# A decoder layer on one core: down projection by two strips with groups of seven block products, and the same in gate/up unit 0

## The diff under test

Every unit now has three groups, unit 0 too, in its own order (gate chunks 3 and 4, group, gate 5 and up 3, group, up 4 and 5, group, gate 6 and 7, up 6 and 7). The sums of x blocks, made during unit 0 before, are made in the last strip of the out projection, ahead of the first pieces of unit 0. The halves are 5 and 6 units instead of 6 and 5. A down projection takes two output strips of 512 columns together, twice; two row tiles by two strips by two token blocks form a group, with two groups in the first half and three in the second. Their x sums (`d_sum`, from `ff`) are made at the start of the first pair. After a pair the `side` banks and `acc` banks are combined into `x_tok`. The core of the diff:

```diff
-HALVES = (6, N_FFN - 6)
+HALVES = (5, N_FFN - 5)
+FIRST_AT, BLOCKS_AT = (2, 8, 14), (4, 10, 16)
+DOWN_GROUPS = (2, 3)
+DOWN_AT = ((6, 12), (6, 12, 18))
...
 ScalarE, last strip of the out projection:
-                piece_highs(0, 4)
+                act.wait_ge(s_summed, 1)
+                act.activation(xs[:, 0, :, :, :], x_sum[:, :, :, :, :], ACT.Copy).then_inc(xs_high, 1)
+                piece_highs(0, 2)
+                raw_high(FIRST_AT[0])
...
+        def first_highs():
+            summed_high(FIRST_AT[0])
+            piece_high(6)
+            move_quads(act, T_FF - 1, 1)
+            piece_high(7)
+            squares(0, 3)
+            raw_high(FIRST_AT[1])
+            new_high(0, 3)
+            root(0)
+            summed_high(FIRST_AT[1])
+            piece_highs(12, 2)
+            raw_high(FIRST_AT[2])
+            summed_high(FIRST_AT[2])
+            act.wait_ge(rms_ready, 1)
+            piece_highs(18, 4)
...
 VectorE:
+        def sum_blocks(t, src, groups):
+            tiles = src[:, 0, 0:2 * groups, :].bitcast(F32), src[:, 1, 0:2 * groups, :].bitcast(F32)
+            chain.step(dve.tensor_tensor(t.rearrange("p g k b n -> p (g k) (b n)"), *tiles, ALU.add))
+            chain.step(dve.tensor_tensor(t[:, :, 1, 1, :], t[:, :, 0, 1, :], t[:, :, 1, 1, :], ALU.add))
+            chain.step(dve.tensor_tensor(t[:, :, 0, 1, :], t[:, :, 0, 0, :], t[:, :, 0, 1, :], ALU.subtract))
+            chain.step(dve.tensor_tensor(t[:, :, 0, 0, :], t[:, :, 1, 1, :], t[:, :, 0, 0, :], ALU.subtract))
+            dve.tensor_tensor(t[:, :, 1, 0, :], t[:, :, 1, 0, :], t[:, :, 0, 0, :], ALU.subtract).then_inc(s_summed, 1)
...
 VectorE, last strip of the out projection:
-                piece_lows(0, 4)
+                dve.wait_ge(xg_ready, 2 * GROUPS)
+                sum_blocks(x_sum[:, :, :, :, :], xg, GROUPS)
+                piece_lows(0, 2)
+                dve.wait_ge(xs_high, 1)
+                dve.tensor_tensor(xs[:, 1, :, :, :], x_sum[:, :, :, :, :], xs[:, 0, :, :, :].bitcast(F32), ALU.subtract).then_inc(xs_ready, 1)
+                sums_1_3(FIRST_AT[0])
+                sum_2(FIRST_AT[0])
+                sum_4(FIRST_AT[0])
+                raw_low(FIRST_AT[0])
             dve.wait_ge(chunk_used, C_OUT + OUT_DONE[n])
             new_x(0, n, (n + 1) % 2)
...
+        def first_lows():
+            summed_low(FIRST_AT[0])
+            sums_1_3(FIRST_AT[1])
+            piece_low(6)
+            sum_2(FIRST_AT[1])
+            piece_low(7)
+            sum_4(FIRST_AT[1])
+            raw_low(FIRST_AT[1])
+            new_low(0, 3)
+            row_sums(0)
+            inverse(0)
+            summed_low(FIRST_AT[1])
...
+        def strips(half, m):
+            i, n = strips_at(half, m), 2 * m
+            end = i + STRIPS[half]
+            up = end - UP_FROM
...
+            if m == 0:
+                sum_blocks(d_sum[:, 0:DOWN_GROUPS[half], :, :, :], ff, DOWN_GROUPS[half])
+                piece_lows(i + 4, 2)
+            first = i + DOWN_AT[half][0]
+            sums_1_3(first)
+            sum_2(first)
...
+            sum_4(first)
+            raw_low(first)
+            summed_low(first)
...
+            piece_lows(up, H_SLOTS)
+            dve.wait_ge(d_first, 2 * half + m + 1)
+            dve.tensor_tensor(e_g[:, 1, :], e_g[:, 0, :], side[:, 1, :], ALU.add).then_inc(d_step, 1)
+            piece_low(up + 6)
+            dve.wait_ge(d_step, steps + 1)
+            dve.tensor_tensor(e_g[:, 2, :], e_g[:, 1, :], side[:, 2, :], ALU.add).then_inc(d_step, 1)
+            piece_low(up + 7)
...
 TensorE:
+        def seven_products(i, block, sums, first, last, up_free, more_gates=False):
+            product(side[:, 0, :], block(0, 0), i, 0, first, last)
+            product(acc[:, 2, :], block(1, 0), i, 1, False, last and not more_gates).then_inc(chunk_used, 1)
+            if first:
+                pe.wait_ge(*up_free)
+            product(acc[:, 0, :], sums(1, 0), i + 1, 1, first, False).then_inc(chunk_used, 1)
+            product(side[:, 3, :], sums(1, 1), i + 2, 0, first, last)
+            product(side[:, 2, :], sums(0, 1), i + 2, 1, first, last).then_inc(chunk_used, 1)
+            product(side[:, 1, :], sums(0, 0), i + 3, 0, first, last)
+            product(acc[:, 3, :], block(1, 1), i + 3, 1, False, last and not more_gates).then_inc(chunk_used, 1)
...
         pe.wait_ge(x_new, 3)
-        for c in range(K_CH):
-            pe.wait_ge(xg_ready, KW * (c + 1))
-            piece_by_token(c, tiles_of_chunk(c), xg, gate_banks, whole if c == 0 else going, c == K_CH - 1)
-        pe.wait_ge(x_new, 4)
-        for c in range(K_CH):
-            piece_by_token(K_CH + c, tiles_of_chunk(c), xg, up_banks, whole if c == 0 else going, c == K_CH - 1)
-        for u in range(1, HALVES[0]):
+        pe.wait_ge(xg_ready, 12)
+        gate_chunk(0, 3, first=True)
+        gate_chunk(1, 4)
+        block_products(0, 0)
+        gate_chunk(6, 5)
+        up_chunk(7, 3, first=True)
+        block_products(0, 1)
...
+        for u in range(1, HALF):
             ff_unit(u)
...
+            for e in range(6):
+                down_chunk(i + e, half, m, groups + e, gate_banks, whole if e == 0 else going, False)
+            strip_products(half, m, 0)
+            down_chunk(i + 10, half, m, groups + 6, gate_banks, going, False)
+            down_chunk(i + 11, half, m, groups + 7, gate_banks, going, False)
+            strip_products(half, m, 1)
```

More of the change, by code:

```diff
@@ L71, with strips_at, groups_of_units, groups_of_strips @@
 W_SLOTS, H_SLOTS = 12, 6
-HALVES = (6, N_FFN - 6)
+HALVES = (5, N_FFN - 5)
+HALF = HALVES[0]
+LAST_UNITS = (HALF - 1, N_FFN - 1)
 GROUPS = 3
-BLOCKS_AT = (4, 10, 16)
-PLAIN, MIXED = 2 * K_CH, 2 * K_CH + 2 * GROUPS
-T_AT = tuple(at + e for at in BLOCKS_AT for e in (2, 3))
+FIRST_AT, BLOCKS_AT = (2, 8, 14), (4, 10, 16)
+UNIT = 2 * K_CH + 2 * GROUPS
 DOWN_CH = tuple(2 * units for units in HALVES)
[L78 to L81, removed]
+DOWN_GROUPS = (2, 3)
+DOWN_AT = ((6, 12), (6, 12, 18))
+STRIPS = tuple(2 * (DOWN_CH[half] + DOWN_GROUPS[half]) for half in range(2))
+UP_FROM = 8
+I_DOWN_0 = UNIT * HALF
+I_REST = I_DOWN_0 + 2 * STRIPS[0]
+I_DOWN_1 = I_REST + UNIT * HALVES[1]
+I_PLE = I_DOWN_1 + 2 * STRIPS[1]
 I_END = I_PLE + PLE_CH * N_WIDE
 def unit_at(u):
[L87 to L93, removed]
+    return UNIT * u if u < HALF else I_REST + UNIT * (u - HALF)
+def strips_at(half, m):
+    return (I_DOWN_0, I_DOWN_1)[half] + STRIPS[half] * m
+def groups_of_units(first, last):
+    return [unit_at(u) + at for u in range(first, last) for at in (BLOCKS_AT if u else FIRST_AT)]
+def groups_of_strips(half):
+    return [strips_at(half, m) + at for m in range(2) for at in DOWN_AT[half]]
+GROUP_AT = groups_of_units(0, HALF) + groups_of_strips(0) + groups_of_units(HALF, N_FFN) + groups_of_strips(1)
+SUMS_BEFORE = {at: 3 * n for n, at in enumerate(GROUP_AT)}
+SUM_PIECES = {at + e for at in GROUP_AT for e in (2, 3)}
+LOADS = [sum(j % W_SLOTS == i % W_SLOTS and j not in SUM_PIECES for j in range(i + 1)) for i in range(I_END)]
 OUT_ORDER = [(n, c) for n in range(D_MODEL // WIDE) for c in range(K_CH)]
@@ L428, in _, with load_strips @@
[L428 to L433, removed]
-            load_unit(u)
[L435 to L439, removed]
+        def load_strips(half, m):
+            i, n, groups = strips_at(half, m), 2 * m, DOWN_GROUPS[half]
+            for e in range(6):
+                load_down(i + e, half, n, groups + e)
+            load_down(i + 6, half, n, 0)
+            if half == 1 and m == 1:
+                move_quads(sp, T_PLE, 0)
+            load_down(i + 7, half, n + 1, 0)
+            load_down(i + 10, half, n, groups + 6)
+            load_down(i + 11, half, n, groups + 7)
+            load_down(i + 12, half, n, 1)
+            load_down(i + 13, half, n + 1, 1)
+            if m == 0:
+                move_quads(sp, T_FF + LAST_UNITS[half], 0)
+            elif half == 1:
+                move_quads(sp, T_PLE + 1, 0)
+            up = groups
+            if half == 1:
+                load_down(i + 16, half, n, 11)
+                load_down(i + 17, half, n + 1, up)
+                load_down(i + 18, half, n, 2)
+                load_down(i + 19, half, n + 1, 2)
+                up += 1
+            for e in range(UP_FROM):
+                load_down(i + STRIPS[half] - UP_FROM + e, half, n + 1, up + e)
@@ new lines, in _ @@
+        load_gate(0, 0, 3)
+        load_gate(1, 0, 4)
+        load_gate(2, 0, 0)
+        load_up(3, 0, 0)
+        load_gate(6, 0, 5)
+        load_up(7, 0, 3)
+        load_gate(8, 0, 1)
+        load_up(9, 0, 1)
+        load_up(12, 0, 4)
+        load_up(13, 0, 5)
+        move_quads(sp, T_FF - 1, 0)
+        load_gate(14, 0, 2)
+        load_up(15, 0, 2)
+        for half in range(2):
+            for c in range(6, K_CH):
+                (load_gate, load_up)[half](12 + 2 * half + c, 0, c)
@@ L440, in _ @@
+        for u in range(1, HALF):
+            load_unit(u)
```

(272 more changed lines are left out.)

230 lines of the change are left out of this document (68 added, 162 removed).

## The program it belongs to

```python
x = x + mixed @ w_out[i]
h = rmsnorm(x, g_ffn[i])
x = x + (silu(h @ w_ffn_gate[i]) * (h @ w_ffn_up[i])) @ w_ffn_down[i]
h = rmsnorm(x, g_ple[i])
x = x + sigmoid(h @ w_ple_gate[i]) * (p[i] @ w_ple_proj[i])
```

## Where the time went without the edit

| what | value |
|---|---|
| time, median of 3 | 1458.45 us (1458.19 to 1458.91) |
| the profiled execution's own time / its span | 1459.92 / 1458.0 us |
| TensorE (PE) busy | 1442.4 us, 99%, 6756 matmuls |
| VectorE (DVE) busy | 1057.2 us, 73% |
| ScalarE (ACT) busy | 743.1 us, 51% |
| chain that ended last | PE 94%, DVE 2%, DMA 1%, ACT 1% |
| DMA | 291.15 MB, mean 200 GB/s |

### Its profile

One profiled execution on the slowest core, in us unless ns is written; L12 is line 12 of the kernel. 1 busy time (PEld: TensorE's weight loads), 2 busy tenths in 40 slices (PEclk: granted clock), 3 DMA queues, 4 the chain that ended last, 5 costly groups with the idle time before them and its releaser, 6 DMA issues.

```text
span 1458.0 us, 18873 instructions
## 1 busy us (share of the span) xinstructions
PE 1442.4 (99%) x6756; PEld 1207.3 (83%) x6756; DVE 1057.2 (73%) x1281; ACT 743.1 (51%) x928; POOL 60.9 (4%) x90
## 2 busy tenths in 40 slices
PE   8999999999999999999999999999999999999997
PEld 7888888888888888888888888888888888888886
DVE  6976776667655567667799999544789999756654
ACT  7544444554454454466455556333455565445644
POOL 3021001100111000000000000000000000000000
PEclk9999999999999999999999999999999999999999
DMA  7666565555655566676566667666466776767651
GB/s 211 201 190 173 165 210 174 173 174 176 188 158 172 177 208 216 235 244 241 188 199 216 210 226 274 209 194 190 142 194 225 231 233 229 233 201 227 234 187 58
DMA packets 183680, 291.15 MB, mean 200 GB/s; under 512 B 18808, under 2 KB 67888, under 8 KB 183344
## 3 DMA queue, kind: packets, MB, share of 16 engines
q1 hardware_dynamic: 177392, 283.89, 61.2%
q10 hardware_dynamic: 6208, 6.20, 1.4%
HBM read 275.87 MB, written 2.11 MB: 191 GB/s over the span
## 4 chain that ended last, share of the span: by engine, by line
PE 94%; DVE 2%; DMA 1%; POOL 1%; ACT 1%; issue 1%; ACTq 0%; DVEq 0%; POOLq 0%
PE acc L1701 23%; PE acc L1677 16%; PE acc L1706 12%; PE acc L1682 8%; PE acc L1556 8%; PE side L1701 6%; PE acc L1565 4%; PE side L1706 3%; PE side L1832 2%; PE side L1829 2%; PE side L1830 2%; PE side L1677 1%; PE acc L1832 1%; PE acc L1829 1%; PE acc L1830 1%; PE side L1682 1%
## 5 line engine op out<-in xcount | busy, mean ns | idle before, releaser
L1270 DVE TENSOR_TENSOR l_ring<-w_ring,h_ring 128x1024 fp32r<-128x1024 f32 x330 | 392.3, 1218 | 101.6 <-ACT h_ring L742 98.5
L742 ACT ACTIVATE h_ring<-w_ring 128x1024 fp32r<-128x1024 f32 x270 | 279.2, 1056 | 235.6 <-PE acc L1706 143.0
L937 DVE TENSOR_TENSOR ls<-ws,hs 128x1024 fp32r<-128x1024 f32 x216 | 262.4, 1235 | 160.2 <-ACT hs L525 155.8
L525 ACT ACTIVATE hs<-ws 128x1024 fp32r<-128x1024 f32 x216 | 225.4, 1057 | 269.8 <-PE acc L1682 116.0
L1701 PE MATMUL acc<-h_ring,xg 128*128 128x512 f32 x1152 | 284.5, 389 | 0.0
L1701 PEld LDWEIGHTS acc<-h_ring,xg 128*128 128x128 f32 x1152 | 216.3, 188 | 44.8
L1677 PE MATMUL acc<-hs,hn 128*128 128x512 f32 (+1 forms) x704 | 171.9, 387 | 0.0
L1706 PE MATMUL acc<-l_ring,xg 128*128 128x512 f32 x576 | 153.9, 389 | 0.0
L1677 PEld LDWEIGHTS acc<-hs,hn 128*128 128x128 f32 x704 | 127.1, 188 | 24.2
L1556 PE MATMUL acc<-hn,hs 128*128 128x512 f32 x560 | 139.9, 394 | 0.1
L1706 PEld LDWEIGHTS acc<-l_ring,xg 128*128 128x128 f32 x576 | 108.1, 188 | 22.4
(11 more groups left out here) (273 smaller groups left out, 1663.1 us busy)
## 6 DMA issues: line engine op xcount, KB each, us to landing
ws<-in_w_in SPq DMA_DIRECT2D x152, 512.0 KB, 4.4
w_ring<-in_w_ffn_gate SPq DMA_DIRECT2D x88, 512.0 KB, 5.4
w_ring<-in_w_ffn_up SPq DMA_DIRECT2D x88, 512.0 KB, 4.5
w_ring<-in_w_ffn_down SPq DMA_DIRECT2D x88, 512.0 KB, 4.4
ws<-in_w_out SPq DMA_DIRECT2D x32, 512.0 KB, 4.9
w_ring<-in_w_ple_gate SPq DMA_DIRECT2D x32, 512.0 KB, 4.1
ws<-in_w_o_b SPq DMA_DIRECT2D x16, 512.0 KB, 4.2
ws<-in_w_o_a SPq DMA_DIRECT2D x16, 512.0 KB, 4.6
```

What stands on the lines that cost most here:

```text
L525: act.activation(hs[:, j, :], ws[:, j, :], ACT.Copy).then_inc(h_split, 1)
L742: act.activation(h_ring[:, i % H_SLOTS, :], w_ring[:, j, :], ACT.Copy).then_inc(h_split, 1)
L937: dve.tensor_tensor(ls[:, j, :], ws[:, j, :], hs[:, j, :].bitcast(F32), ALU.subtract).then_inc(l_split, 1)
L1270: dve.tensor_tensor(l_ring[:, j, :], w_ring[:, j, :], h_ring[:, i % H_SLOTS, :].bitcast(F32), ALU.subtract).then_inc(l_split, 1)
```

## Measured

The edit cost 0.83% of the run time.

The changed kernel takes 1471.69 us (median of 4, 1469.17 to 1472.17) against 1458.6 us before: 13.1 us slower, ratio 1.0083 with a 95% interval of 1.007 to 1.0096. The profiled execution took 1472.11 us, its span 1470.3 us, 12.3 us more than the span before.

A forecast was written before the change was run, and what follows sets the result against it. TensorE was taken to bound the kernel: -8.8 us saved, +9.5 us of waits in unit 0 and +1.5 us at the strips' start gave +2.2 us. Forecast 1460.5 us, range 1456 to 1465.

The forecast's parts named there:

- The saving: Unit 0 and down strips: 13 more groups each save three matmuls, 39 x 0.226 = 8.8 us off TensorE.
- Unit 0: Start of unit 0: block sums and VectorE's ordered work delay TensorE, about 6.5 us in first group, 3 us in second.
- the strips have the room, except at their start: Down strips: VectorE, busy 58 of 100 us, can take the added work; 1.5 us of waiting allowed at their start.
- The way named for a slower end: After unit 0: VectorE never catches up, late strips wait at every group, 1465 us; chance of slower 0.40.

The follow-up runs named there:

- unit 0's part alone: Against the changed kernel, the four plain strips were restored; unit 0 kept its three groups and the sums ahead of it: 1468.73 us, ratio 1.0066 to before.
- the strips' part alone: Against the changed kernel, unit 0 was made plain again with its sums inside it; the paired strips kept their ten groups: 1460.08 us, ratio 1.001 to before.

## Review

### Why the prediction was partly right and still wrong

The forecast was 1460.5 us, no change (its sum, 2.2 us on 1458.45, gives 1460.65); measured were 1471.69 us, slower by 13.1. The main cause is unit 0, where TensorE lost 12.0 us; the last strip pairs and the hand-over behind them lost another 8.0, and the matmuls that fell away saved 8.8.

- **The saving was right.** 39 matmuls fell away; at 0.227 us (a plain piece of 12 every 2.72 us in the timeline) that is 8.8 us of the engine that sets the end.
- **Unit 0 is the main cause, and it was foreseen.** With unit 0's part alone and the plain strips the kernel took 1468.73 us, 9.8 over before; with the strips' part alone 1460.08 us, 1.2 over before. Mechanism and order came as forecast: VectorE makes the block sums (4.1 us) before the first pieces, ScalarE waits for them and copies them, so TensorE starts 2.5 us late (forecast 2.6); the new x starts 10.6 us later than before, and with two summed low parts behind it VectorE was done at 670.0 where the forecast said near 670, so the first group ended late, at 671.4; the summed pieces of the second group stand behind the last x tiles and the root, another 2.2 us wait. ScalarE and VectorE work their lists in order, so TensorE gets a piece only when all that stands ahead of it is done. The Trainium skill, "TensorE: Matmul & The Clock Gate", section "Architectural detail: the array is 16× 32×32, not 1× 128×128", says that these engines' queues are strictly first in, first out; the trace agrees: ScalarE sat idle 5.50 us for the sums, and once it had copied them it split three pieces in a row from 655.70, with no wait for a transfer.
- **Unit 0 was mis-sized: 9.5 us forecast, 12.0 measured.** Up to the end of the first group it lost 7.0 us (forecast 6.5), behind it 5.0 (forecast 3). The waits are about 9.1 us of the 12.0. The other 2.9 us were in no term: after the 2.5 us and 2.2 us waits TensorE's granted clock fell to 0.50, its 1.2 GHz level, for some 3.3 us each, from 658.2 to 661.5 and from 681.9 to 685.3. As half of the first stretch, some 1.7 us, is in the 7.0, the near match with 6.5 is partly luck.
- **The step that failed: "the strips have the room, except at their start", 1.5 us.** The start of the third pair cost 1.6 us, as sized. But the average room, 58 of 100 us busy, came from plain strips; with the groups in them VectorE was busy 69 of 80 us (1230 to 1310). A group adds more than its three weight sums (2.6 us): one whole and one half low part come on top (1.22 + 0.69 us), which the forecast left out. And an average says nothing of the order of work in the last pair. There VectorE has to do, in order, the low parts of x tiles (2.2 us, after a wait of 1.4 us for ScalarE) between the first and the second group's pieces, and TensorE waited 2.2 us for a low part: 4.2 us with the half clock behind it. Moving these x tiles behind the second group, with the same load on VectorE, took the changed kernel to 1466.25 us, 5.4 less, of which 4.2 lie in this stretch by the traces: the order was the cause there, not the load.
- **A term was left out: the hand-over after the last pair, 2.2 us.** The last addition into `x_tok` stands on VectorE behind x tiles that ScalarE makes late: it first spent 5.3 us starting their transfers (from 1354.62) and split two pieces. In the kernel before the last new x started at 1351.41, 0.2 us after the next stage's first matmul (1351.2); after, it started at 1369.08 and that matmul at 1361.3. So the last x tiles came too late, and TensorE waited 0.5 and 1.1 us for a piece and for x tiles at 1378 and 1382. From that first matmul to the end of the span the kernel before took 106.8 us and the changed one 109.0; with unit 0's part alone it was 106.8, with the strips' part alone 108.95, so the paired strips cause it. No run took this wait away.
- **The sum.** -8.8 + 12.0 + 1.6 + 4.2 + 2.2 = +11.2 us, of the profile's +12.3; 0.7 more lay ahead of unit 0 and 0.4 is not placed. With the strips alone the 6.8 us saved by 30 matmuls are nearly all given back by the last three of these terms (1.6 + 2.5 + 2.2 = 6.3, the clock having stayed up in its profiled execution), which is why that kernel is level with the one before.
- **The way named for a slower end did not come about.** It was that VectorE never catches up and the late strips wait at every group. TensorE waits nowhere from 720 to 1230 us, though VectorE is busy 466 of those 510 us, and in the last two pairs it waits at two places.

How much the sums' place and unit 0's groups each cost is only roughly told apart: with the strips, a plain unit 0 and the sums ahead of it the kernel took 1467.16 us, 7.1 over the same with the sums inside unit 0, but part of that is half clock in the last strip pair, and the late start was longer there (3.94 us) than in the changed kernel (2.49). The changed kernel with another order in unit 0 was not tried, so whether unit 0's groups could be had without waits stays open.

### What to carry to other kernels

Where an engine that prepares operands works in order, price a saving on the bottleneck at each hand-over of stages, by writing down what stands ahead of the first operand there; a busy share over a whole stage hides it. Work that only a later step needs (sums of blocks, x tiles of a stage to come) belongs behind the pieces that the bottleneck takes next: moving one such item back by a group was worth 4.2 us here. And a wait of some us of TensorE may cost more than its length, since it may come back at half clock.

### What the runs showed of the hardware that was not expected

Three waits of TensorE, 2.5, 2.2 and 2.2 us long, between stretches of full work, were each followed in the changed kernel by about 3.3 us at a granted clock of 0.50; single waits of 1.1 us were not. But the fall is not sure. With unit 0's part alone a wait of 2.36 us ahead of the first piece left the clock at 1.00, and there it fell at 665.4, behind waits of 1.7 and 0.5 us. With the strips alone the same 2.2 us wait in the last pair left the clock at 1.00, and the piece behind it took 2.7 us where the changed kernel's took 4.35.

Changed kernel, and then the strips alone, in the timeline of the last pair:

```profile
1319.18 1.21 PE L1837 MATMUL acc<-l_ring,ff 128*128 128x512 f32 x4 [2.23 <-DVE l_ring L1348]
1320.23 3.52 PE L1832 MATMUL acc<-h_ring,ff 128*128 128x512 f32 x8
1323.55 1.19 PE L1837 MATMUL acc<-l_ring,ff 128*128 128x512 f32 x4
```

```profile
1308.57 1.19 PE L1821 MATMUL acc<-l_ring,ff 128*128 128x512 f32 x4 [2.22 <-DVE l_ring L1340]
1309.60 1.99 PE L1816 MATMUL acc<-h_ring,ff 128*128 128x512 f32 x8
1311.42 1.07 PE L1821 MATMUL acc<-l_ring,ff 128*128 128x512 f32 x4
```

Eight matmuls take 3.3 us from start to the next start in the first, 1.8 us in the second. This may be part of why the strips alone spread by 4.0 us over ten runs and the kernel before by 2.0 us over thirteen. For the strips alone the record points that way: the two runs whose mean granted clock was 0.999 took 1458.02 and 1459.8 us, the eight at 0.997 or 0.998 took 1459.06 to 1462.07. For the kernel before it does not: runs at 0.999 lie among those at 0.998. Neither is shown, as one run of each was profiled.

Issuing transfers also holds ScalarE: eight of them on its queue took 5.3 us at 667.8, and the next split on it began at 673.22.
